# Up-projection of token blocks 1 and 2 by seven block products instead of eight, with the weight sums formed in block 0

## The chip, the cores and the metric

One Trainium2 chip; the same program runs on its 8 cores, each on its own data (one prompt stream and four sample streams a core). Nothing is exchanged between cores. The time is the device time of the slowest core, in microseconds (us).

## The reference

A hybrid layer: token mixers on x, then a post-norm and a gated feed-forward part. What matters here is its last part, per token row of 1024 values:

```python
h = layer_norm(DEEPNORM_ALPHA * x + m @ w_o, ln1_g, ln1_b)
a, b = jnp.split(h @ w_up, 2, axis=-1)        # w_up: 1024 x 5632, so a and b have 2816 columns
y = layer_norm(DEEPNORM_ALPHA * h + (jax.nn.silu(a) * b) @ w_down, ln2_g, ln2_b)
```

A core has 2304 tokens. The matmuls run in bf16 with fp32 sums.

## The kernel before

The 2304 tokens are taken in three blocks s = 0, 1, 2 of TS = 768 (six tiles t of 128, two chunks ci of CW = 384). Each block goes through the mixers (QK, V, G, O, U, CV), the merge (M), the output projection (OUT), the transposes of h (HT), the up-projection (UP) and the down-projection (DN). One generator, steps(), yields the order of all work as tuples. Each engine has its own program that walks through this one list in order and issues what is its own; semaphores tie them together. So the place of a step in steps() is its place in the queue of every engine that has a part in it.

Plan walks the same list once to hand out the eight PSUM banks (take and give; a bank is reused in the order in which it was given back), four scratch pieces, and the 12 places of 4 KB per partition that hold weight blocks. A weight block is 128 x 2048; POOL's DMA queue loads it from fp32 in DRAM into bf16, as soon as a place is free, in the order of weight_blocks(), so about 12 blocks ahead. made(g) is the semaphore of TensorE's end of a group, taken(g) that of its reader having emptied the bank.

The up-projection: w_up is held as blocks ("UA", jp) for a and ("UB", jp) for b, jp = 0 to 10, each all 1024 rows x 256 columns. A step ("UP", s, j, ci, name) is one half block j = 2 jp or 2 jp + 1 and one chunk ci: eight matmuls (L856), weights 128x128 against hT of 128x384. ACT writes Silu of UA's bank to a scratch piece (L965); DVE multiplies UB's bank by it into zT[j], in bf16 (L1168). The first NEARLY = 6 values of j run ci = 0 between the OUT and HT steps and ci = 1 after them, with ln1(t) on DVE behind each (a 1024-wide operation, L1059, that finishes h in fp32). DN(t, nh) then runs 22 matmuls over all j for tile t (L865). DVE adds its result to h (L1175); fin norms and stores y.

OUT(t, nh) is eight matmuls over the rows of mT (L839) and waits, in front of the first, for the last of the merges of its chunk (L1138). POOL's own work is small: 128x1 operations for the norms (L1230, L1246, L1249) and the issue of the weight loads (L1222). SP's queue carries all other loads and stores and the DMA transposes.

Of the kernel before, what the change touches and what calls it, by code (L numbers as in the profile page):

```python
# [164 lines left out]


def steps():
# [1239 lines left out]
```

## Time and profile before

| | |
|---|---|
| median of the runs | 1604.39 us |
| lowest, highest of 3 | 1598.63, 1673.48 us |
| profiled execution | 1608.41 us |
| span of its slowest core (core 3) | 1607.4 us |
| spans of the eight cores | 1592.8 to 1607.4 us |
| PE busy | 1566.2 us, 97% |
| DVE busy | 823.9 us, 51% |
| ACT busy | 428.9 us, 27% |
| POOL busy | 253.6 us, 16% |
| DMA moved | 207.42 MB |

Busy time is summed over the instructions of an engine. A matmul's own duration (326 ns for 384 columns) overlaps with the next one's; the step from one to the next is what it costs. In rows of the timeline the first number is the start and the second the duration; what stands in brackets is the idle time ahead and what ended it. An "x3" joins instructions that follow each other.

### The profile page before, as it was taken

What the parts mean: (1) busy time and instruction counts of PE and PEld (TensorE: products, weight loads), DVE (VectorE), ACT (ScalarE), POOL (GpSimd) and SP (SyncE); (2) the same over time, 40 slices, a digit from 0 to 9 for tenths busy, and PEclk for the clock granted to TensorE, in tenths of its full rate; (3) what the DMA queues carried; (4) which work ended last, traced back from release to release, by engine and by line L of the source; (5) the groups of instructions that cost most, each with busy time, mean ns of one, the idle gap of its engine ahead of it and who ended that gap; (6) DMA issues with size and microseconds to landing.
All of it is one profiled execution on the core that took longest, in us unless ns stands there. A gap on an engine that the chain in (4) does not pass through costs nothing.

```text
span 1607.4 us, 26730 instructions; the slowest of 8 cores (1592.8 to 1607.4 us)
## 1 busy us (share of the span) xinstructions
PE 1566.2 (97%) x9118; PEld 866.1 (54%) x9118; DVE 823.9 (51%) x1528; ACT 428.9 (27%) x857; POOL 253.6 (16%) x468
## 2 busy tenths in 40 slices
PE   5999999999999999979999999999999999999997
PEld 2555566655664455545665566544555566556654
DVE  3566672266223756657424732266666842473226
ACT  1555411112110055542111211004555211121100
POOL 1122210112001312211100211022222210021101
PEclk9999999999999999999999999999999999999999
DMA  9996696569863599999654995359999865468521
GB/s 185 150 116 98 97 200 104 83 117 171 162 105 55 126 198 188 115 88 191 120 110 82 166 185 103 56 108 191 142 157 186 166 136 112 82 129 158 101 44 79
DMA packets 87779, 207.42 MB, mean 129 GB/s; under 512 B 32992, under 2 KB 34656, under 8 KB 87648
## 3 DMA queue, kind: packets, MB, share of 16 engines
q0 software_dynamic: 40752, 149.70, 57.3%
q1 hardware_dynamic: 46320, 54.96, 19.2%
q8 instruction: 78, 1.28, 0.3%
q10 hardware_dynamic: 576, 1.05, 0.2%
q14 instruction: 53, 0.43, 0.1%
HBM read 329.11 MB, written 19.96 MB: 217 GB/s over the span
## 4 chain that ended last, share of the span: by engine, by line
PE 95%; DMA 1%; DVE 1%; issue 1%; POOL 0%; DVEq 0%; ACTq 0%; POOLq 0%
PE P L856 21%; PE P L744 15%; PE P L805 12%; PE P L828 12%; PE P L865 9%; PE P L817 8%; PE P L723 8%; PE P L839 4%; PE P L796 2%; PE P L778 2%; PE P L768 1%; DMA sb_xT<-xT 1%; PE P L733 1%; DMA sb_RA<-wb 1%; PE P L846 1%
## 5 line engine op out<-in xcount | busy, mean ns | idle before, releaser
L856 PE MATMUL P<-sb_R,sb_W 128*128 128x384 bf16 x2112 | 345.7, 326 | 0.0
L856 PEld LDWEIGHTS P<-sb_R,sb_W 128*128 128x128 bf16 x2112 | 206.3, 98 | 136.0 <-issue 0.6
L1222 POOL DMA_DIRECT2D sb_W<-wb x278 | 152.9, 554 | 760.2 <-PE P L856 287.0
L744 PE MATMUL P<-sb_W,sb_xT 128*128 128x512 bf16 x1104 | 255.0, 379 | 0.0
L805 PE MATMUL P<-sb_xT,sb_W 128*128 128x384 bf16 x1152 | 197.7, 328 | 11.2 <-issue 11.2
L744 PEld LDWEIGHTS P<-sb_W,sb_xT 128*128 128x128 bf16 x1104 | 106.7, 98 | 125.2 <-issue 2.8
L723 PE MATMUL P<-sb_xT,sb_W 128*128 128x384 bf16 x768 | 143.7, 333 | 16.8 <-ACT sb_xT L892 12.3
L805 PEld LDWEIGHTS P<-sb_xT,sb_W 128*128 128x128 bf16 x1152 | 112.0, 98 | 87.5 <-issue 14.1
L1134 DVE TENSOR_TENSOR sb_scr<-P,sb_scr 128x384 f32<-128x384 f32 x96 | 53.5, 558 | 197.1 <-PE P L817 165.6
L965 ACT ACTIVATE sb_scr<-P 128x384 f32<-128x384 f32 x132 | 64.7, 490 | 265.1 <-PE P L856 265.1
L828 PE MATMUL P<-sb_xT,sb_W 128*128 128x384 bf16 x768 | 133.1, 326 | 0.0
L817 PE MATMUL P<-sb_RA,sb_W 128*128 128x384 bf16 x768 | 132.7, 326 | 0.0
L957 ACT ACTIVATE sb_scr<-P 128x384 f32<-128x384 f32 x96 | 46.8, 490 | 268.0 <-DVE sb_mT L1138 210.4
L1076 DVE TENSOR_TENSOR sb_sTm<-P,sb_maskt 128x128 bf16<-128x128 f32 x72 | 20.9, 291 | 177.5 <-PE P L760 177.5
L723 PEld LDWEIGHTS P<-sb_xT,sb_W 128*128 128x128 bf16 x768 | 73.4, 99 | 67.9 <-issue 23.7
L828 PEld LDWEIGHTS P<-sb_xT,sb_W 128*128 128x128 bf16 x768 | 75.2, 98 | 50.3
L817 PEld LDWEIGHTS P<-sb_RA,sb_W 128*128 128x128 bf16 x768 | 75.1, 98 | 50.3
L897 ACT ACTIVATE sb_hset<-P 128x512 bf16<-128x512 f32 x72 | 42.9, 596 | 203.1 <-PE P L744 178.8
L940 ACT ACTIVATE sb_Sbf<-sb_St 128x512 bf16<-128x512 f32 x104 | 63.8, 630 | 77.2 <-DVE sb_St L1099 71.3
L1099 DVE SCALAR_TENSOR_TENSOR sb_St<-sb_St,P 128x512 f32<-128x512 f32 x120 | 77.0, 683 | 0.2 <-issue 0.2
L1168 DVE TENSOR_TENSOR sb_mT<-P,sb_scr 128x384 bf16<-128x384 f32 x48 | 26.8, 557 | 98.0 <-PE P L856 98.0
L1230 POOL TENSOR_TENSOR sb_stat<-sb_stat,sb_ucar 128x1 f32<-128x1 f32 x36 | 37.7, 1046 | 242.9 <-DVE sb_stat L1053 242.9
(101 smaller groups left out, 1728.0 us busy)
## 6 DMA issues: line engine op xcount, KB each, us to landing
sb_W<-wb POOLq DMA_DIRECT2D x278, 512.0 KB, 10.3
sb_xres<-xp SPq DMA_DIRECT2D x16, 512.0 KB, 12.0
sb_xres<-sret SPq DMA_DIRECT2D x16, 512.0 KB, 10.7
ss_o<-sb_xres SPq DMA_DIRECT2D x16, 512.0 KB, 23.6
yp<-sb_RA SPq DMA_DIRECT2D x15, 512.0 KB, 3.8
sb_lnp<-lnp SPq DMA_DIRECT2D x12, 512.0 KB, 11.3
sb_xT<-xT POOLq DMA_DIRECT2D x5, 768.0 KB, 13.1
sb_cst<-cs SPq DMA_DIRECT2D x6, 384.0 KB, 12.7
```

What stands on the lines that cost most here:

```text
L723: mm = pe.do.matmul(ps[:, 0:CW], wk(kc, hf * 128, hf * 128 + 128), xT[ci](kc), start=(kc == 0), stop=(kc == 7))
L744: mm = pe.do.matmul(ps[:, :], xT[chunk(t)](4 * kh + i, *xcols(t)), wk(i), start=(kh == 0 and i == 0), stop=(kh == 1 and i == 3))
L805: mm = pe.do.matmul(ps[:, 0:CW], wk(kc, c % 2 * 128, c % 2 * 128 + 128), xT[ci](kc), start=(kc == 0), stop=(kc == 7))
L817: mm = pe.do.matmul(ps[:, 0:CW], wk(i, c % 2 * 128, c % 2 * 128 + 128), goT[ci](8 * kh + i), start=(kh == 0 and i == 0), stop=(kh == 1 and ...
L828: mm = pe.do.matmul(ps[:, 0:CW], wk(kc, c % 2 * 128, c % 2 * 128 + 128), cvT(kc, ci * CW, ci * CW + CW) if name == "CO" else xT[ci](kc), s ...
L839: mm = pe.do.matmul(ps[:, :], mT(4 * kh + i, t * 128, t * 128 + 128), wk(i), start=(kh == 0 and i == 0), stop=(kh == 1 and i == 3))
L856: mm = pe.do.matmul(ps[:, 0:CW], wk(kc, j % 2 * 128, j % 2 * 128 + 128), hT(kc, ci * CW, ci * CW + CW), start=(kc == 0), stop=(kc == 7))
L865: mm = pe.do.matmul(ps[:, :], zT[j](0, t * 128, t * 128 + 128), wv(s, key, 4)(row), start=(i == 0), stop=(i == NJ - 1))
L940: act.do.activation(out=Sbf(a + hf), in_=St(2 * h + hf), func=AF.Copy).then_inc(*state_cast.up((s, h, t + 1)))
L965: act.do.activation(out=into_scratch(st), in_=P[plan.bank[st]][:, 0:CW], func=AF.Silu).then_inc(free[plan.bank[st]], 1)
L1099: dve.do.scalar_tensor_tensor(out=St(a), in0=St(a), scalar=float(cdec[0, h]), in1=P[plan.bank[g]][:, :], op0=ALU.mult, op1=ALU.add).then_i ...
L1222: pool.do.dma_start(out=View(WR, place * 4096, 1, 2048, BF16)(0), in_=w_d[BLK[key]]).then_inc(*w_in[place].up((s, key)))
```

## The change

For blocks 1 and 2 and jp = 3 to 10, the product of a 1024 x 256 weight block with h of 768 tokens is split into quarters (two halves of the rows, two of the columns; two chunks of tokens) and formed with Strassen's seven products in place of eight. Each product is four matmuls (step "SM").

- The seven weight matrices of each block (sums, differences, two plain copies) are formed on DVE in block 0 (step "WC", one per j from 6 on, mix_weights), in two staging areas, and stored from there by SP's queue in bf16 to a DRAM tensor su. In blocks 1 and 2 SP's queue loads them as blocks "SU" of four products each: 28 a block, where 16 blocks UA and UB were loaded.
- The five sums of quarters of h are formed on DVE (step "HC", mix_h) in the NEARLY steps of blocks 1 and 2; ln1 moves from there to behind the pairs jp.
- ACT copies products 1, 3 and 2 out of PSUM to fp32 in SBUF. POOL forms 3-2 and 1+3-2. DVE adds products 5, 4, 6 and 7 from PSUM (step "SC", combine), POOL subtracts in between; for UA, ACT applies Silu; for UB, DVE multiplies each quarter by its gate into zT.
- OUT waits for each merge just ahead of the matmul that reads it.
- The reload of an UA or UB place of block 0 waits for its mix too. The first writes of block 1 into head 0's buffers, which the staging areas share, wait for the last stores.

```diff
+SEVEN = 7
+PRODUCTS = (1, 3, 2, 6, 7, 5, 4)
+QUARTER = {7: (0, 0), 5: (0, 1), 4: (1, 0), 6: (1, 1)}
+QUARTER_IN = {6: 0, 4: 1, 5: 2, 7: 3}
+JP0 = NEARLY // 2
...
-            yield ("ln1", s, j)
-        yield ("ldln", s, 1)
-        for j in range(NEARLY, NJ):
-            for ci in range(2):
-                yield ("UP", s, j, ci, "UA")
-                yield ("UP", s, j, ci, "UB")
+            if s == 0:
+                yield ("ln1", s, j)
+            elif j < 5:
+                yield ("HC", s, j)
+        if s == 0:
+            yield ("ldln", s, 1)
+            for j in range(NEARLY, NJ):
+                for ci in range(2):
+                    yield ("UP", s, j, ci, "UA")
+                    if ci == 0:
+                        yield ("WC", j // 2, "UA" if j % 2 == 0 else "UB")
+                    yield ("UP", s, j, ci, "UB")
+        else:
+            for jp in range(JP0, NJ // 2):
+                for name in ("UA", "UB"):
+                    for m in range(SEVEN):
+                        yield ("SM", s, jp, name, m)
+                    yield ("SC", s, jp, name)
+                if jp - JP0 < NT:
+                    yield ("ln1", s, jp - JP0)
+                if jp - JP0 == NT - 1:
+                    yield ("ldln", s, 1)
...
+        elif k == "SM":
+            s, jp, name, m = a
+            self.take(st)
+            if PRODUCTS[m] in (1, 2, 3):
+                self.give(st)
+            return [(s, ("SU", unit(jp, name, m) // 4))]
+        elif k == "SC":
+            for n in (5, 4, 6, 7):
+                self.give(("SM", *a, PRODUCTS.index(n)))
...
+        kept = {("UA", 0): [View(EX, 1536 * i, 1, CW, F32)(0) for i in range(3)] + [View(OG_, 0, 1, CW, F32)(0)],
+                ("UA", 1): [View(XR, 3072 + 1536 * i, 1, CW, F32)(0) for i in range(3)] + [View(SBF, 0, 1, CW, F32)(0)],
+                ("UB", 0): [scr(i, 0, CW) for i in range(4)]}
+        stage = [[View(SET[0], 0, 7, 512, BF16)], [View(SET[0], 7168, 5, 512, BF16), View(GG, 0, 2, 512, BF16)]]
...
                 elif k == "OUT":
                     _, s, t, nh = st
-                    pe.wait_ge(*merged.ev((s, 7, chunk(t))))
                     ps = bank(st)
                     for kh in range(2):
                         pe.wait_ge(*loaded(s, ("O", nh, kh)))
                         wk = wv(s, ("O", nh, kh), 4)
                         for i in range(4):
+                            pe.wait_ge(*merged.ev((s, 4 * kh + i, chunk(t))))
...
+                elif k == "SM":
+                    _, s, jp, name, m = st
+                    n = PRODUCTS[m]
...
+                    i = unit(jp, name, m)
+                    pe.wait_ge(*loaded(s, ("SU", i // 4)))
+                    wk = wv(s, ("SU", i // 4), 16)
+                    ps = bank(st)
+                    for kc in range(4):
+                        right = hmix[n](kc) if n in hmix else hT(kc, 0, CW) if n == 2 else hT(4 + kc, CW, TS)
+                        mm = pe.do.matmul(ps[:, 0:CW], wk(4 * (i % 4) + kc), right, start=(kc == 0), stop=(kc == 3))
...
+                elif k == "SM":
+                    _, s, jp, name, m = st
+                    n = PRODUCTS[m]
+                    if n in (1, 3, 2):
...
+                        act.do.activation(out=keep_in(jp, name)[n - 1], in_=P[plan.bank[st]][:, 0:CW], func=AF.Copy).then_inc(free[plan.bank[st]], 1)
+                        if name == "UB" and n == 2:
+                            for i in (6, 4, 5, 7):
+                                c = keep_in(jp, "UA")[QUARTER_IN[i]]
+                                act.wait_ge(*taken(product(s, jp, "UA", i)))
...
+                                act.do.activation(out=c, in_=c, func=AF.Silu).then_inc(*silued.up((s, jp, i)))
...
+            def mix_weights(jp, name):
...
+                if i >= 2:
+                    dve.wait_ge(*stored[i % 2].ev(i - 2))
+                else:
+                    dve.wait_ge(*taken(("HT", 0, NT - 1)))
+                for m, n in enumerate(PRODUCTS):
...
+                    if r is None:
+                        mix = dve.do.tensor_copy(out=out, in_=l)
+                    else:
+                        mix = dve.do.tensor_tensor(out=out, in0=l, in1=r, op=op)
+                mix.then_inc(*weights_mixed.up(i))
...
+            def combine(s, jp, name):
+
+                keep = keep_in(jp, name)
+                gates = keep_in(jp, "UA")
+
+                def add(n, kept):
+
+                    g = product(s, jp, name, n)
+                    dve.wait_ge(*made(g))
+                    dve.do.tensor_tensor(out=keep[QUARTER_IN[n]], in0=P[plan.bank[g]][:, 0:CW], in1=kept, op=ALU.add).then_inc(free[plan.bank[g]], 1)
+
+                def gate(n):
+                    j, ci = QUARTER[n]
+                    dve.wait_ge(*silued.ev((s, jp, n)))
+                    dve.wait_ge(*taken(product(s, jp, name, n)))
+                    dve.do.tensor_tensor(out=zT[2 * jp + j](0, ci * CW, ci * CW + CW), in0=keep[QUARTER_IN[n]], in1=gates[QUARTER_IN[n]],
+                                         op=ALU.mult).then_inc(*gated_up.up((s, jp, n)))
+
+                dve.wait_ge(*apart.ev((s, jp, name, "3-2")))
+                for n in (5, 4):
+                    dve.wait_ge(*taken(product(s, jp, name, n - 2)))
+                    add(n, keep[n - 3])
+                    if name == "UB":
+                        gate(n)
+                dve.wait_ge(*apart.ev((s, jp, name, "1+3-2")))
+                add(6, keep[3])
+                if name == "UA":
+                    dve.wait_ge(*taken(product(s, jp, name, 4)))
+                    dve.wait_ge(*taken(product(s, jp, name, 6)))
+                    dve.do.tensor_tensor(out=keep[3], in0=keep[3], in1=keep[1], op=ALU.add).then_inc(*gathered.up((s, jp)))
+                else:
+                    gate(6)
+                dve.wait_ge(*apart.ev((s, jp, name, "1+4-5")))
+                add(7, keep[3])
+                if name == "UB":
+                    gate(7)
...
+                elif k == "SM" and PRODUCTS[st[4]] == 2:
+                    _, s, jp, name, m = st
+                    x1, x2, x3, d = keep_in(jp, name)
+                    for n in (1, 3, 2):
+                        pool.wait_ge(*taken(product(s, jp, name, n)))
+                    pool.do.tensor_tensor(out=d, in0=x3, in1=x2, op=ALU.subtract).then_inc(*apart.up((s, jp, name, "3-2")))
+                    pool.wait_ge(*apart.ev((s, jp, name, "3-2")))
+                    pool.do.tensor_tensor(out=d, in0=x1, in1=d, op=ALU.add).then_inc(*apart.up((s, jp, name, "1+3-2")))
+                elif k == "SC":
+                    _, s, jp, name = st
+                    c22, c21, c12, d = keep_in(jp, name)
+                    for n in (5, 4, 6):
+                        pool.wait_ge(*taken(product(s, jp, name, n)))
+                    if name == "UA":
+                        pool.wait_ge(*gathered.ev((s, jp)))
+                    else:
+                        pool.do.tensor_tensor(out=d, in0=d, in1=c21, op=ALU.add).then_inc(*apart.up((s, jp, name, "1+3+4")))
+                        pool.wait_ge(*apart.ev((s, jp, name, "1+3+4")))
+                    pool.do.tensor_tensor(out=d, in0=d, in1=c12, op=ALU.subtract).then_inc(*apart.up((s, jp, name, "1+4-5")))
...
+            def load_mixed(step):
+
+                for s, key in plan.loads.get(step, []):
+                    if key[0] == "SU":
+                        place = plan.slot[s, key]
+                        sp.wait_ge(*made(plan.slot_before[s, key]))
...
+                        sp.do.dma_start(out=View(WR, place * 4096, 1, 2048, BF16)(0), in_=su_d[:, 2048 * key[1]:2048 * key[1] + 2048]).then_inc(su_in[place].sem, 16)
```

## Rows read from the trace of the kernel before

**Rows 1.** The cores: span and mean granted clock.

```profile
core 3: 1607.4 us, clock 0.994
```

**Rows 2.** The page, part 1: busy time, share of the span, instructions.

```profile
PE 1566.2 (97%) x9118; PEld 866.1 (54%) x9118; DVE 823.9 (51%) x1528; ACT 428.9 (27%) x857; POOL 253.6 (16%) x468
```

**Rows 3.** The chain in order of time: start us, us, what.

```profile
916.91 102.70 PE P L856 x632
...
1055.45 4.75 PE P L865 x22
```

**Rows 4.** The timeline of PE, then of DVE, around OUT(3, 0) and T(5) of block 1.

```profile
892.46 1.89 PE L839 MATMUL P<-sb_W,sb_mT 128*128 128x512 bf16 x8 [1.58 <-DVE sb_mT L1138]
...
916.30 0.61 PE L846 MATMUL P<-sb_idb,sb_gg 128*128 128x128 bf16 x8
...
913.11 1.28 DVE L1059 SCALAR_TENSOR_TENSOR sb_gg<-sb_RA,sb_stat,sb_lnp 128x1024 bf16<-128x1024 f32 x1 [0.18 <-DVE sb_RA L1056]
```

**Rows 5.** Groups by line and shape: what xcount, busy us, mean ns, idle before.

```profile
L965 ACT ACTIVATE sb_scr<-P 128x384 f32<-128x384 f32 x132 | 64.7, 490 | 265.1 <-PE P L856 265.1
...
L1168 DVE TENSOR_TENSOR sb_mT<-P,sb_scr 128x384 bf16<-128x384 f32 x48 | 26.8, 557 | 98.0 <-PE P L856 98.0
...
L1222 POOL DMA_DIRECT2D sb_W<-wb x278 | 152.9, 554 | 760.2 <-PE P L856 287.0 <-PE P L828 203.6 <-PE P L805 127.0
...
L1230 POOL TENSOR_TENSOR sb_stat<-sb_stat,sb_ucar 128x1 f32<-128x1 f32 x36 | 37.7, 1046 | 242.9 <-DVE sb_stat L1053 242.9
L1246 POOL TENSOR_SCALAR sb_stat<-sb_stat,sb_vec 128x1 f32<-128x1 f32 x72 | 20.4, 283 | 325.9 <-ACT sb_junk L926 325.9
...
L1053 DVE TENSOR_SCALAR sb_stat<-sb_stat 128x1 f32<-128x1 f32 x36 | 5.6, 154 | 3.8
```

**Rows 6.** The timeline of DVE in block 0's down-projection: independent and dependent steps.

```profile
533.91 1.28 DVE L1059 SCALAR_TENSOR_TENSOR sb_RA<-sb_RA,sb_stat,sb_lnp 128x1024 f32<-128x1024 f32 x1 [0.17 <-DVE sb_RA L1056]
535.11 0.55 DVE L982 TENSOR_TENSOR sb_scr<-P,sb_cst 128x384 f32<-128x384 f32 x1
535.58 0.55 DVE L983 TENSOR_TENSOR sb_scr<-P,sb_cst 128x384 f32<-128x384 f32 x1
...
536.51 0.55 DVE L986 TENSOR_TENSOR sb_scr<-P,sb_cst 128x384 f32<-128x384 f32 x1
537.16 0.56 DVE L988 TENSOR_TENSOR sb_hset<-sb_scr 128x384 bf16<-128x384 f32 x1
```

**Rows 7.** The timeline of DVE, then POOL, at 532 us.

```profile
532.38 0.15 DVE L1053 TENSOR_SCALAR sb_stat<-sb_stat 128x1 f32<-128x1 f32 x1
532.46 1.28 DVE L1056 SCALAR_TENSOR_TENSOR sb_RA<-sb_RA,sb_stat,sb_lnp 128x1024 f32<-128x1024 f32 x1
...
532.68 1.46 POOL L1230 TENSOR_TENSOR sb_stat<-sb_stat,sb_ucar 128x1 f32<-128x1 f32 x1 [4.55 <-DVE sb_stat L1053]
```

**Rows 8.** The timeline of DVE, then POOL, at 911 us.

```profile
911.18 0.56 DVE L1168 TENSOR_TENSOR sb_hset<-P,sb_scr 128x384 bf16<-128x384 f32 x1
...
911.31 0.56 POOL L1230 TENSOR_TENSOR sb_stat<-sb_stat,sb_ucar 128x1 f32<-128x1 f32 x1 [2.77 <-DVE sb_stat L1053]
```

**Rows 9.** The page, part 6: DMA issues, KB each, us to landing.

```profile
ss_o<-sb_xres SPq DMA_DIRECT2D x16, 512.0 KB, 23.6
yp<-sb_RA SPq DMA_DIRECT2D x15, 512.0 KB, 3.8
```

**Rows 10.** Windows: busy of PE, PEld, DVE, ACT, POOL, then PEclk, DMA share, GB/s.

```profile
397.50:440.00 42.50, 42.50 (x263) 25.58 (x262) 11.66 (x19) 7.85 (x16) 4.30 (x8) 1.00 0.94 171
440.00:482.00 42.00, 42.00 (x261) 25.30 (x259) 9.11 (x17) 7.85 (x16) 4.30 (x8) 1.00 0.60 101
...
482.00:520.00 38.00, 38.00 (x184) 17.85 (x183) 11.37 (x19) 0.49 (x1) 4.29 (x8) 1.00 0.29 48
...
1580.00:1590.00 10.00, 10.00 (x49) 4.52 (x47) 8.36 (x13) 0.00 (x0) 2.91 (x2) 1.00 0.27 107
```

**Rows 11.** A window of the same view, block 1's head 3.

```profile
712.00:725.00 13.00, 1.79 (x11) 0.80 (x10) 2.84 (x8) 1.23 (x4) 1.60 (x3) 0.76 0.55 20
```

More of the change, by code:

```diff
@@ L314, in __init__ @@
         self.piece = [None] * 4
-        queue = [(s, key) for s in range(NST) for key in blocks]
-        left = {(s, key): {"V": 6, "G": 6, "O": 6, "D": 6}.get(key[0], 4) for s in range(NST) for key in blocks}
+        quarters = [("SU", i) for i in range(NSU)]
+        keys = [list(blocks)]
+        for s in range(1, NST):
+            keys.append([key for key in blocks if not (key[0] in ("UA", "UB") and key[1] >= JP0)])
+            at = keys[s].index(("D", 0))
+            keys[s][at:at] = quarters
+        queue = [(s, key) for s in range(NST) for key in keys[s]]
+        left = {(s, key): {"V": 6, "G": 6, "O": 6, "D": 6}.get(key[0], 4) for s, key in queue}
         for s in range(NST):
@@ L327, in load @@
                 self.slot[block] = place
+                key = block[1][0]
+                if block != (0, ("K", 0)):
+                    turns[place, key == "SU"] = turns.get((place, key == "SU"), 0) + 1
+                    self.slot_turn[block] = turns[place, key == "SU"]
                 self.slot_before[block] = emptied[place]
@@ L651, in build_program @@
         sp_out = landing("sp")
+        su_in = [landing(f"su{i}") for i in range(NWB)]
+        stored = [landing(f"stored{i}") for i in range(2)]
         cs_out, cp_out = landing("cs_o"), landing("cp_o")
@@ L895, in scalar_program @@
                     _, s, h, t = g
+                    if (s, h) == (1, 0):
+                        for i in range(2):
+                            act.wait_ge(*stored[i].ev("last"))
                     act.wait_ge(*made(g))
@@ L978, in rope @@
                 dst = (kT if w == "K" else qT)[h % 2]
+                if (s, h) == (1, 0):
+                    for i in range(2):
+                        dve.wait_ge(*stored[i].ev("last"))
                 r = [piece(("rope", s, h, w, ci, i)) for i in range(4)]
@@ new lines, in mix_h @@
+            def mix_h(s, i):
+                n, a, b, op = ((1, 0, 3, ALU.add), (3, 1, 3, ALU.subtract), (6, 0, 1, ALU.add), (7, 2, 3, ALU.add), (4, 2, 0, ALU.subtract))[i]
+                (va, ra, ca), (vb, rb, cb) = quarter[a], quarter[b]
+                for t in range(NT):
+                    dve.wait_ge(*taken(("HT", s, t)))
+                dve.do.tensor_tensor(out=hmix[n].full, in0=va(ra, ca, ca + CW), in1=vb(rb, cb, cb + CW), op=op).then_inc(*h_mixed.up((s, n)))
+            def combine(s, jp, name):
[29 more added lines that the diff above has]
+                    gate(7)
```

78 lines of the change are left out of this document (74 added, 4 removed).

## The prediction

> **What bounds the kernel now.** I read the cores first: the profile is of the slowest core, 1607.4 us, with TensorE at a granted clock of 0.994 of its 2.4 GHz level, so the clock explains nothing [rows 1]. Then the busy shares: PE 97%, DVE 51%, ACT 27%, POOL 16% [rows 2]. The chain in order of time says the same stage by stage: the up-projection behind the transposes is one unbroken piece of 632 matmuls in 102.70 us, 0.1625 us each, and the down-projection follows with 22 matmuls in 4.75 us, 0.216 each [rows 3]. TensorE alone sets the time, so a matmul less is time less, as long as the other four engines keep up with the shorter stage.
>
> **The matmuls removed.** Per pair jp, the up-projection issues 2 names x 2 halves x 2 chunks x 8 = 64 matmuls of 128x384; seven products of four make 2 x 28 = 56. Eight pairs in each of blocks 1 and 2: 128 fewer, 128 x 0.1625 = 20.8 us. That is the ceiling of the gain of this part. TensorE's time for a pair falls from 10.4 to 9.1 us.
>
> **OUT's finer wait.** In each block TensorE idles 1.58 us in front of OUT(3, 0) for the last merge [rows 4]. Seven of the eight matmuls need only earlier merges (7 x 0.216 = 1.5 us), so they move into the hole. What is late next could be the transposes: T(5) starts at 916.30 and its operand, the DVE write at 913.11 of 1.28 us, ended at 914.39 [rows 4], 1.9 us of slack, more than 1.5. I take 3 x 1.5 = -4.5 us; bounds 0 and -4.8.
>
> **What DVE and POOL get in blocks 1 and 2.** Each product must leave its bank. ACT copies products 1, 3, 2 (six per pair), and applies Silu to four sums: ten operations of about 0.49 us [rows 5], 4.9 us of 9.1, no bound. DVE, per pair: eight adds out of PSUM, one gather, four gates, 13 instructions of 128x384, and in six of eight pairs the ln1 that is moved here out of the NEARLY steps. POOL: 3-2, 1+3-2, 1+4-5 for UA and the same with 1+3+4 for UB, seven tensor_tensor. Steps of DVE from start to start are 0.47 us where the next does not depend on it, 0.65 us where it waits for the result (536.51 to 537.16), 1.20 us for a 1024-wide one [rows 6]. By work alone DVE needs 13 x 0.47 + 1.20 = 7.3 us, under 9.1. But the two engines take turns, and DVE runs in order, so I follow one pair.
>
> The POOL operation on 128x384 is not in the trace. Its nearest rows: a 128x1 tensor_scalar of 0.283 us [rows 5] and a 128x1 tensor_tensor of 0.56 us [rows 8]. DVE's 128x1 tensor_scalar is 0.154 us, so POOL takes 0.283 / 0.154 = 1.84 times DVE's time for the same form, and 1.84 x 0.557 = 1.02 us. Below, no less than DVE's own 0.56; above, POOL's longest run of a 128x1 (1.46 us [rows 7]) plus DVE's 0.40 for the elements, 1.9 us. I take 1.02. A result of DVE starts POOL 0.15 us after its end (532.53 to 532.68 [rows 7]), and DVE itself 0.10 after (537.06 to 537.16 [rows 6]); I take 0.15 for every result that POOL waits for and 0.10 for every one that DVE waits for. The Trainium skill (GPSIMD Engine Reference, Performance versus the Vector engine) gives 4497 ns for a tensor_tensor of 2048 fp32 elements, against 2293 on VectorE; scaled to 384 that is an estimate of 1.0 to 1.1 us. By that the sum would stay as it is.
>
> Start at the UA gather, time 0. Gather ends 0.56; POOL 1+4-5 from 0.71 to 1.73; DVE, idle till then, adds product 7 at 1.83. POOL's UB differences: 1.73 to 2.75 and 2.90 to 3.92. DVE: add 5 at 2.85, gate 3.50, add 4 3.97, gate 4.62, add 6 5.09, ends 5.65; gate 6 at 5.74. POOL 5.80 to 6.82 and 6.97 to 7.99. DVE: add 7 at 8.09, gate 8.74, ln1 9.21, next add 5 10.41, add 4 10.88, add 6 11.35, next gather 12.00. So one pair takes 12.0 us (10.9 without ln1, where POOL's next difference is the later one), against 9.1 us of TensorE. The eight banks cannot hide this: TensorE's product 7 of a unit needs add 5 of the unit before.
>
> **Contention.** POOL's 128x1 tensor_tensor takes 0.56 us at 911.31, beside a DVE gate that reads PSUM and one SBUF tile, but 1.46 us at 532.68, and ends 0.40 us after the DVE instruction of 532.46, which reads two SBUF tiles, ended [rows 7, 8]. The mean of the L1230 line, 1046 ns [rows 5], lies between the two. So the two wait for each other where both read SBUF. The four gates, the gather and ln1 read two SBUF tiles, and all POOL sums do. Put in: gate 5 waits for POOL (3.92 for 3.50), POOL's 1+3+4 waits for gate 6, (6.72 for 5.80), gate 7 waits for POOL's next difference (9.93), POOL's following one waits for ln1, which ends at 11.68, and runs to 12.70; add 6 at 12.80, gather 13.45. A pair takes 13.45 us, 12.3 without ln1. The Trainium skill (SBUF — State Buffer, the part on engine ports and contention) says that a VectorE instruction with two SBUF inputs and a GpSimd instruction that reads SBUF exclude each other for a whole instruction. By this rule the pair is 13.45, without it 12.0. The trace agrees for POOL waiting; that DVE waits too no row here shows.
>
> **The stage.** Count from the first unit of jp 3. Before: 512 x 0.1625 = 83.2 us, and 20 down matmuls, 4.3 us, until the last z of chunk 0 is read: 87.5. After: the first gather comes at about 5.8 (product 5 made at 3.9, product 4 at 4.55, then add 5, add 4, add 6). Seven pairs follow, six with ln1, and the last gate. With contention: 5.8 + 6 x 13.45 + 12.3 + 10.2 = 109.0; without: 5.8 + 72 + 10.9 + 9.3 = 98.0. This last gate is the z that the 21st matmul of the first DN needs, so only the 4.3 us of DN cover it. Two blocks: 2 x 21.5 = +43.0 us with contention, 2 x 10.5 = +21.0 without; the 20.8 us of matmuls are inside these.
>
> **Queues.** SU loads sit on SP's queue, 28 a block of 0.5 MB in bf16, in place of 16 loads that read 1 MB; SP's waits before them (ldx, next) are on work that is over by then, and ldln comes behind the last of them. POOL still issues the D blocks and the next K and Q: 12 in the second half of the stage, 0.55 us each [rows 5]. Five of them fall in front of a POOL sum on the chain: 2 x 5 x 0.55 = +5.5 us; bounds 0 and 13.
>
> **Block 0.** Seven mixes of 128x512 per unit, one unit per 5.2 us of TensorE. Bounds: 0.15 us each (DVE's 128x1 [rows 5]) and 0.60 (between the steps for 384 and 1024 [rows 6]): 1.1 to 4.2 us; with two gates, 0.94, DVE fits in 5.2, barely at the upper end. The Trainium skill (VectorE: DVE Perf Modes, The perf-mode tier table) gives tensor_tensor on bf16 in SBUF twice the rate of fp32: an estimate of 0.34 us each, and the sum would be the same. The stores: 16 of 0.92 MB. A lone y store of 0.5 MB lands in 3.8 us [rows 9], and the window with only such stores moves 107 GB/s at a share of 0.27, about 396 GB/s [rows 10]: 2.3 us of all 16 DMA engines each, 37 us in all. The stage already has 0.94 x 42.5 + 0.60 x 42 = 65 us of its 84.5 [rows 10]; 102 don't fit, but the 38 us behind it run at 0.29 [rows 10]. DVE waits for the store two units back, so a store has about 7.4 us. Alone it takes 5; interleaved I take 7 to 8 and charge 0, since the eight banks and 4.3 us of DN cover the rest. If that cover is gone the price is the third rival. mix_h puts at most 1.8 us (1.5 x 1.20 for 1536 elements) in ln1's place, 1.20; with the gate's 0.47 that fits the 2.6 us of a step: 0.
>
> **Sum.** 43.0 + 5.5 - 4.5 = +44 on the profiled execution's own 1608.4 us (span 1607.4 and 1 us around it): 1652.4. That execution is 4.0 us above the median of the runs shown, 1604.4; on the median's scale 1648.
>
> **Rivals.** *Turns without mutual exclusion*: 21.0 + 5.5 - 4.5 = +22, 1626. For it: no row shows DVE waiting for POOL. Against: POOL's 1.46. *POOL is quick and TensorE stays the bound* (the other side): at 0.56 us a pair takes 12.0 - 4 x 0.46 = 10.2 us, 9.1 without ln1, the last gate comes at 5.8 + 61.2 + 9.1 + 7.5 = 83.6, 3.9 earlier than now: -7.8 - 4.5 = -12, 1592; the floor with all matmuls gained is 1604.4 - 20.8 - 4.5 = 1579. It decides below a POOL sum of about 0.76 us without contention, 0.42 with it. Against it: the 0.28 that 128x1 costs already. *Stores bound block 0*: an ss_o store of 0.5 MB lands in 23.6 us at the median where the queues are full [rows 9]. At 12 us a unit takes (3 + 12) / 2 = 7.5 us, 16 x 2.3 = 37, less 4.3 of cover and some of the banks: +25, 1673. *The PE clock*: where TensorE stood still for 11.2 of 13 us, the granted clock was 0.76 [rows 11]. With a third of each pair idle it may fall; at 1.2 GHz 56 matmuls take 18.2 us and TensorE would bound again, above 1690.
>
> **How the numbers follow.** Forecast 0.43; without exclusion 0.25; quick POOL 0.16; stores 0.12; clock, or a POOL sum near its upper bound (4 x 0.88 x 16 = +56), 0.04. Two per cent (32 us) is about what a measurement of this kernel tells from no change. Slower by more: forecast, stores, clock, less what of the forecast ends below 1636: 0.56. Within: 0.43. Faster by over 2% needs 1572, below the floor: 0.01. The range reaches from the quick POOL's 1592 to 1680, past the stores; the likeliest one's own is 1630 to 1668.
>
> **What would show it.** Right: in the up-projection of blocks 1 and 2 TensorE idle 3 to 5 us per pair, released by DVE; POOL sums of 1.0 us or more; DVE waiting on POOL four times a pair; a pair of 12 to 13.5 us; the hole at OUT(3, 0) gone; block 0's stage still 102.7 us. Wrong: POOL sums under 0.76 us, PE busy throughout with pairs of 9.1 us, or DVE in block 0 waiting for stores.

## The result and the profile after

| | before | after |
|---|---|---|
| median of the first comparison | 1601.5 us | 1666.1 us |
| profiled execution's span, slowest core | 1607.4 us | 1662.5 us |
| ratio, 95% interval | 1 | 1.0393 [1.0346, 1.044] |
| DVE busy | 823.9 us | 950.6 us |
| POOL busy | 253.6 us | 354.7 us |

In some executions the cores of a die ran at a lower granted clock; the ratios and the experiments' times leave those out, the two medians of the table do not. The change costs 3.9%, about 63 us. Forecast were 1648, +44 us, in a range of 1592 to 1680.

The busy shares (the page of the kernel after, part 1) answer to [rows 2]: TensorE is busy for 10 us less in a span 55 us longer (20.8 us of matmuls were removed; a matmul ahead of a wait counts its whole 0.33 us, and some ran at a lower clock, as told below).

```profile
PE 1556.2 (94%) x8905; PEld 852.1 (51%) x8990; DVE 950.6 (57%) x1794; ACT 477.1 (29%) x953; POOL 354.7 (21%) x548
```

The stages, by the timeline of TensorE: T(5) (the eight transposes into hT's last tile) and the first matmul that reads the last z of chunk 0 (sb_xres) in block 1, then the same matmul in block 0. Before, T(5) stood at 916.30 [rows 4] and that matmul at 1023.77, 107.5 us later, as in all three blocks. The timeline of TensorE before:

```profile
1023.77 0.59 PE L865 MATMUL P<-sb_W,sb_xres 128*128 128x512 bf16 x2
```

And T(5) of block 1 in the kernel after:

```profile
924.17 0.61 PE L928 MATMUL P<-sb_idb,sb_gg 128*128 128x128 bf16 x8
```

Here is that matmul in block 1, by the same timeline; the first line is the start of the down-projection, where TensorE already waits for UA's add 7 (the addition of product 7):

```profile
1046.77 1.67 PE L962 MATMUL P<-sb_W,sb_hset 128*128 128x512 bf16 x7 [1.45 <-DVE sb_Sbf L1223]
...
1053.99 1.01 PE L962 MATMUL P<-sb_W,sb_xres 128*128 128x512 bf16 x2 [2.96 <-DVE sb_xres L1229]
```

And in block 0, again TensorE's timeline:

```profile
502.51 0.38 PE L962 MATMUL P<-sb_W,sb_xres 128*128 128x512 bf16 x1
508.33 0.58 PE L962 MATMUL P<-sb_W,sb_xres 128*128 128x512 bf16 x1 [5.44 <-DVE sb_xres L1358]
508.71 3.62 PE L962 MATMUL P<-sb_W,sb_hset 128*128 128x512 bf16 x8
```

924.17 to 1053.99 is 129.8 us, 22.3 more than before, and block 2 has the same 129.8: +44.6 together. From block 0's T(5) at 379.03 to block 1's at 924.17 are 545.1 us; before, on a core without the 11.2 us hole in head 3, 522.4. With 1.5 us saved at OUT that is +24 for block 0 (+22.5 on another core, so 23.5 is taken; over the eight cores it is 16 to 24). 44.6 + 23.5, less the 4.5 forecast for OUT, is 63.6: the whole of it.

**Blocks 1 and 2.** The timeline of DVE in one pair of block 1, in the kernel after (time, duration, engine, line, operation; in brackets the wait ahead of it):

```profile
985.29 0.56 DVE L1223 TENSOR_TENSOR sb_scr<-P,sb_scr 128x384 f32<-128x384 f32 x1 [2.16 <-POOL sb_scr L1474]
985.95 0.56 DVE L1229 TENSOR_TENSOR sb_ub<-sb_scr,sb_og 128x384 bf16<-128x384 f32 x1
986.42 2.02 DVE L1183 SCALAR_TENSOR_TENSOR sb_RA<-sb_RA,sb_stat,sb_lnp 128x1024 f32<-128x1024 f32 x1
988.37 1.01 DVE L1223 TENSOR_TENSOR sb_xres<-P,sb_xres 128x384 f32<-128x384 f32 x2
...
989.94 0.56 DVE L1243 TENSOR_TENSOR sb_Sbf<-sb_Sbf,sb_xres 128x384 f32<-128x384 f32 x1
991.82 0.56 DVE L1223 TENSOR_TENSOR sb_Sbf<-P,sb_Sbf 128x384 f32<-128x384 f32 x1 [1.31 <-POOL sb_Sbf L1474]
992.84 0.56 DVE L1223 TENSOR_TENSOR sb_scr<-P,sb_scr 128x384 f32<-128x384 f32 x1 [0.47 <-POOL sb_scr L1461]
...
998.57 0.56 DVE L1223 TENSOR_TENSOR sb_scr<-P,sb_scr 128x384 f32<-128x384 f32 x1 [2.16 <-POOL sb_scr L1474]
```

POOL's timeline of the same time:

```profile
984.12 0.99 POOL L1474 TENSOR_TENSOR sb_scr<-sb_scr 128x384 f32<-128x384 f32 x1
985.07 0.99 POOL L1461 TENSOR_TENSOR sb_Sbf<-sb_xres 128x384 f32<-128x384 f32 x1
986.21 1.15 POOL L1463 TENSOR_TENSOR sb_Sbf<-sb_xres,sb_Sbf 128x384 f32<-128x384 f32 x1
990.65 1.00 POOL L1474 TENSOR_TENSOR sb_Sbf<-sb_Sbf,sb_xres 128x384 f32<-128x384 f32 x1 [3.29 <-DVE sb_Sbf L1243]
991.60 0.99 POOL L1461 TENSOR_TENSOR sb_scr<-sb_scr 128x384 f32<-128x384 f32 x1
992.74 1.00 POOL L1463 TENSOR_TENSOR sb_scr<-sb_scr 128x384 f32<-128x384 f32 x1
995.89 1.37 POOL L1472 TENSOR_TENSOR sb_scr<-sb_scr 128x384 f32<-128x384 f32 x1 [2.16 <-DVE sb_scr L1223]
997.41 0.99 POOL L1474 TENSOR_TENSOR sb_scr<-sb_scr 128x384 f32<-128x384 f32 x1
```

And TensorE's, the two groups that had to wait:

```profile
985.99 1.46 PE L953 MATMUL P<-sb_hset,sb_W 128*128 128x384 bf16 x8 [2.05 <-DVE sb_scr L1223]
...
992.52 1.46 PE L953 MATMUL P<-sb_hset,sb_W 128*128 128x384 bf16 x8 [1.35 <-DVE sb_Sbf L1223]
```

A pair is UA and UB of one jp. L1474 is 1+4-5, L1461 3-2, L1463 1+3-2, L1472 1+3+4; L1223 are the adds, L1243 the gather (the sum of two quarters that UA needs), L1229 the gates, L1183 ln1. From add 7 to add 7 (985.29 to 998.57) a pair takes 13.28 us; forecast were 13.45. DVE waits for POOL four times, 1.31 + 0.47 + 2.16 us and once inside ln1. TensorE waits 2.05 and 1.35 us at the banks that DVE frees late. POOL's sums take 1.00 us, except where they start beside a DVE instruction with two inputs in SBUF: 1+3+4 takes 1.37 (it started at 995.89, beside gate 6 of 995.85), and 1+3-2 takes 1.15 beside ln1 (986.21). And ln1 takes 2.02 us, where [rows 6] had 1.28: POOL's 1+3-2 was under way until 987.36, on other tiles than ln1's. So DVE waits too, and the wait stands inside the instruction's own duration, not as idle time.

**Block 0.** The timeline of DVE in block 0's up-projection, with two rows of TensorE (L1204 is the first mix of a group, L1358 the gates):

```profile
442.44 0.42 DVE L1204 TENSOR_TENSOR sb_hset<-sb_W 128x512 bf16<-128x512 bf16 x1 [5.04 <-DMA su<-sb_gg]
...
444.53 1.02 DVE L1358 TENSOR_TENSOR sb_ub<-P,sb_scr 128x384 bf16<-128x384 f32 x2
...
447.16 0.42 DVE L1204 TENSOR_TENSOR sb_hset<-sb_W 128x512 bf16<-128x512 bf16 x1 [1.62 <-DMA su<-sb_hset]
...
455.32 0.43 DVE L1204 TENSOR_TENSOR sb_hset<-sb_W 128x512 bf16<-128x512 bf16 x1 [5.05 <-DMA su<-sb_gg]
...
457.40 1.01 DVE L1358 TENSOR_TENSOR sb_mT<-P,sb_scr 128x384 bf16<-128x384 f32 x2
...
445.23 10.56 PE L938 MATMUL P<-sb_R,sb_W 128*128 128x384 bf16 x64 [1.13 <-DVE sb_ub L1358]
...
458.10 12.24 PE L938 MATMUL P<-sb_R,sb_W 128*128 128x384 bf16 x64 [2.31 <-DVE sb_mT L1358]
459.30 0.42 DVE L1204 TENSOR_TENSOR sb_hset<-sb_W 128x512 bf16<-128x512 bf16 x1 [0.88 <-DMA su<-sb_hset]
...
468.66 0.42 DVE L1204 TENSOR_TENSOR sb_hset<-sb_W 128x512 bf16<-128x512 bf16 x1 [6.26 <-DMA su<-sb_gg]
```

The seven mixes take 2.0 us (DVE's bf16 tensor_tensor is 0.42 us for 512 columns, 0.34 from start to start), but DVE waits 5.05 and 6.26 us for the store two units back (0.88 and 1.62 in between). Two units take 444.53 to 457.40, 12.87 us for 10.4 of matmuls; TensorE waits 2.31 us at 458.10, and the 64 matmuls behind that wait take 12.24 us, where the 64 at 445.23 took 10.56: the granted clock was 0.87 from 458.10 to 471.40. Why DVE waits, the windows show. They are of core 2, with the columns of [rows 10]: the stage of block 1 first, then that of block 0, where [rows 10] had shares of 0.94 and 0.60; now the DMA engines are full throughout.

```profile
944.00:1055.00 111.00, 81.56 (x472) 44.67 (x472) 69.50 (x111) 39.63 (x80) 65.58 (x68) 0.99 0.64 151
...
397.00:508.00 111.00, 94.14 (x546) 53.88 (x544) 52.20 (x147) 16.21 (x33) 8.97 (x17) 0.96 0.98 229
```

The DMA issues (the page after, part 6) have the stores; the columns are the count, the size of one and the median from issue to landing:

```profile
su<-sb_hset SPq DMA_DIRECT2D x8, 896.0 KB, 10.3
```

These eight stores land after 10.3 us at the median, where 7 to 8 were taken; those of the other staging area go in two parts, which take 4.0 and 10.2.

### The profile page after: what moved, and what is told of

Its sections match the earlier page's. It is cut to its first block, busy times and chain, and to the rows that moved or that the text cites. A ratio compares the mean times of both kernels' runs of the same rounds, so it can differ in the third digit from the quotient of the medians.

```text
span 1662.5 us, 27800 instructions; the slowest of 8 cores (1649.8 to 1662.5 us)
## 1 busy us (share of the span) xinstructions
PE 1556.2 (94%) x8905; PEld 852.1 (51%) x8990; DVE 950.6 (57%) x1794; ACT 477.1 (29%) x953; POOL 354.7 (21%) x548
## 3 DMA queue, kind: packets, MB, share of 16 engines
q8 instruction: 78, 1.28, 0.3%
## 4 chain that ended last, share of the span: by engine, by line
PE 78%; DVE 7%; DMA 6%; issue 4%; POOL 4%; DVEq 0%; SPq 0%; POOLq 0%; ACT 0%; ACTq 0%
PE P L826 14%; PE P L887 11%; PE P L910 11%; PE P L962 8%; PE P L899 8%; PE P L805 7%; PE P L938 6%; DMA su<-sb_gg 5%; PE P L921 4%; DVE sb_scr L1223 2%; PE P L878 2%; PE P L860 2%; POOL sb_scr L1472 1%; POOL sb_scr L1461 1%; POOL sb_scr L1474 1%
## 5 line engine op out<-in xcount | busy, mean ns | idle before, releaser
L1420 POOL DMA_DIRECT2D sb_W<-wb x246 | 135.8, 558 | 593.9 <-PE P L910 203.5
L826 PE MATMUL P<-sb_W,sb_xT 128*128 128x512 bf16 x1076 | 251.6, 379 | 1.5 <-issue 0.4
L938 PE MATMUL P<-sb_R,sb_W 128*128 128x384 bf16 x1088 | 183.6, 330 | 11.7 <-DVE sb_ub L1358 6.4
L938 PEld LDWEIGHTS P<-sb_R,sb_W 128*128 128x128 bf16 x1088 | 106.7, 99 | 85.2 <-issue 18.0
L953 PE MATMUL P<-sb_hset,sb_W 128*128 128x384 bf16 x512 | 95.5, 325 | 50.4 <-DVE sb_scr L1223 29.3
L1057 ACT ACTIVATE sb_scr<-P 128x384 f32<-128x384 f32 x96 | 46.8, 491 | 268.0 <-DVE sb_mT L1328 211.0
L953 PEld LDWEIGHTS P<-sb_hset,sb_W 128*128 128x128 bf16 x512 | 47.3, 97 | 92.3 <-issue 64.0
L1444 POOL TENSOR_SCALAR sb_stat<-sb_stat,sb_vec 128x1 f32<-128x1 f32 x72 | 20.7, 287 | 313.2 <-ACT sb_junk L1026 313.2
## 6 DMA issues: line engine op xcount, KB each, us to landing
sb_xres<-sret SPq DMA_DIRECT2D x16, 512.0 KB, 11.5
su<-sb_hset SPq DMA_DIRECT2D x8, 896.0 KB, 10.3
```

The lines of the kernel that those rows point to most:

```text
L826: mm = pe.do.matmul(ps[:, :], xT[chunk(t)](4 * kh + i, *xcols(t)), wk(i), start=(kh == 0 and i == 0), stop=(kh == 1 and i == 3))
L938: mm = pe.do.matmul(ps[:, 0:CW], wk(kc, j % 2 * 128, j % 2 * 128 + 128), hT(kc, ci * CW, ci * CW + CW), start=(kc == 0), stop=(kc == 7))
L953: mm = pe.do.matmul(ps[:, 0:CW], wk(4 * (i % 4) + kc), right, start=(kc == 0), stop=(kc == 3))
L1420: pool.do.dma_start(out=View(WR, place * 4096, 1, 2048, BF16)(0), in_=w_d[BLK[key]]).then_inc(w_in[place].sem, 16)
```

## The experiments

Diffs are against the changed kernel unless said otherwise. "Stretch" is T(5) to the matmul on the last z of chunk 0: 107.5 us before, 129.8 after, in blocks 1 and 2. All ratios are to the kernel before.

**e1: POOL's sums on one column.**

```diff
-pool.do.tensor_tensor(out=d, in0=x3, in1=x2, op=ALU.subtract)
+pool.do.tensor_tensor(out=d[:, 0:1], in0=x3[:, 0:1], in1=x2[:, 0:1], op=ALU.subtract)
...
-pool.do.tensor_tensor(out=d, in0=d, in1=c12, op=ALU.subtract)
+pool.do.tensor_tensor(out=d[:, 0:1], in0=d[:, 0:1], in1=c12[:, 0:1], op=ALU.subtract)
```

The other two places are cut in the same way.

> The changed kernel with POOL's seven sums per pair cut to one column of 384 (that part of the computation is left out; every wait and order is kept). Theory (DVE and POOL take turns, four POOL sums stand in each pair's chain, and both exclude each other where both read two or more SBUF tiles): a sum falls from 1.00 us to 0.3 to 0.55, the pair from 13.28 to 9.5 to 10.5 us, the up-projection of blocks 1 and 2 gives back 20 to 25 us each: 1.008 to 1.015 of the kernel before. Rival (DVE's 13 to 14 instructions and their waits set the pair, whatever POOL does): pair above 12, ratio above 1.03.

1606.9 us against 1597.4, a ratio of 1.006, from one run, so without an interval. The groups of POOL in 944 to 1030 us:

```profile
L1472 POOL TENSOR_TENSOR sb_scr<-sb_scr 128x1 f32<-128x1 f32 x8 | 4.5, 562 | 20.2 <-DVE sb_scr L1223 20.2
...
L1461 POOL TENSOR_TENSOR sb_scr<-sb_scr 128x1 f32<-128x1 f32 x8 | 1.5, 192 | 0.8 <-ACT sb_scr L1077 0.6
...
L1463 POOL TENSOR_TENSOR sb_scr<-sb_scr 128x1 f32<-128x1 f32 x8 | 1.5, 190 | 1.4 <-POOL sb_scr L1461 0.4
```

A sum is 0.19 us, less than expected, where nothing holds it up; 1+3+4 (L1472), which starts beside gate 6, takes 0.56 for the same one column. A pair takes 9.54 us (add 7 to add 7) and the stretch 101.3, 28.5 less than in the change. All instructions of DVE, ACT and TensorE and all handovers are still there: the length of POOL's sums, and what it holds up, is the whole loss of blocks 1 and 2. The rival (DVE alone sets the pair) falls.

**e2: ln1 back in the NEARLY steps.**

```diff
-            elif j < 5:
-                yield ("HC", s, j)
+            else:
+                yield ("ln1", s, j)
+                if j < 5:
+                    yield ("HC", s, j)
...
-                if jp - JP0 < NT:
-                    yield ("ln1", s, jp - JP0)
```

> The changed kernel with ln1 put back into the NEARLY steps, in front of mix_h. Theory with mutual exclusion: ln1 takes 1.95 us from start to start in the changed kernel, not 1.20, so the six pairs of a block get 1.9 us shorter (13.28 to about 11.4), -23 us: 1.024 to 1.027 of before. Rival (turns alone): 1.1 to 1.2 us a pair, -14 us: 1.031. In the NEARLY steps DVE has 0.47 + 1.20 + 0.87 = 2.54 us for 2.60 of TensorE: nothing lost there.

1.0294 [1.0174, 1.0415]; a pair 11.56 us (990.27 to 1001.83, gate 7 to gate 7), the stretch 120.5 and 118.4 us on one core, 121.1 and 119.1 on another, 9 to 11 less than in the change. By what was expected, turns alone give 7 a block, exclusion 11.5: the pair says exclusion (-1.72 of -1.9). The ratio is a little above what was expected, with an interval that holds both.

**e3: gates with one SBUF input**, on top of e2. The gates leave out the additions: they multiply the bare product out of PSUM.

```diff
-dve.do.tensor_tensor(out=zT[...], in0=keep[QUARTER_IN[n]], in1=gates[QUARTER_IN[n]], op=ALU.mult).then_inc(*gated_up.up((s, jp, n)))
+dve.do.tensor_tensor(out=zT[...], in0=P[plan.bank[g]][:, 0:CW], in1=gates[QUARTER_IN[n]], op=ALU.mult).then_inc(free[plan.bank[g]], 1)
```

> As e2, and the four gates of a pair read the product from its PSUM bank instead of the sum from SBUF, so that they have one SBUF input (z is then wrong in value: the gate multiplies the bare product; the bank is given back by the gate, not by the add). Same instructions, same waits. Theory with mutual exclusion: gates 5, 6 and 7 no longer hold up POOL or wait for it, 0.9 to 1.3 us less a pair than in e2, -14 to -20 us: 1.012 to 1.018. Rival (turns alone, an SBUF input more makes no difference): as e2, the gate stays 0.56 us and the POOL sum 1.00 in both.

1.0203 [1.0076, 1.033], and beside e2, run on the same chip, 1634.4 for 1649.0 us. The group of 1+3+4 of POOL in 944 to 1030 us, in e2 (count, then busy us and mean ns, then idle ahead of it):

```profile
L1472 POOL TENSOR_TENSOR sb_scr<-sb_scr 128x384 f32<-128x384 f32 x6 | 8.2, 1368 | 12.1 <-DVE sb_scr L1223 12.1
```

The same group in e3, where its line is 1474:

```profile
L1474 POOL TENSOR_TENSOR sb_scr<-sb_scr 128x384 f32<-128x384 f32 x7 | 6.9, 991 | 12.5 <-DVE sb_scr L1224 12.5
```

1+3+4 falls from 1368 to 991 ns: the DVE gate beside it no longer reads two SBUF tiles, and its place and length are as before. A pair takes 10.92 us (984.85 to 995.77), 0.64 less than in e2, the stretch 115.2 to 116.2, 2 to 5 less. Exclusion between DVE and POOL is shown: they do not run side by side where both read their inputs from SBUF, two on DVE's side. Its price for the gates was put too high (0.9 to 1.3 us), since gate 5 mostly misses POOL's sum. In 944 to 1039 us DVE is busy 58.3 and POOL 59.2 of 95 us: neither is full, they wait for each other.

**e4: the sums on DVE**, on top of e2.

```diff
-pool.do.tensor_tensor(out=d, in0=x3, in1=x2, op=ALU.subtract).then_inc(*apart.up((s, jp, name, "3-2")))
+dve.do.tensor_tensor(out=d, in0=x3, in1=x2, op=ALU.subtract).then_inc(*apart.up((s, jp, name, "3-2")))
...
-pool.do.tensor_tensor(out=d, in0=d, in1=c12, op=ALU.subtract).then_inc(*apart.up((s, jp, name, "1+4-5")))
+dve.do.tensor_tensor(out=d, in0=d, in1=keep[2], op=ALU.subtract).then_inc(*apart.up((s, jp, name, "1+4-5")))
```

All seven sums of a pair move so; DVE issues each where it waited for it.

> As e2, and DVE itself forms the seven sums that POOL formed, at the same places in its order. Theory: the cost of a sum in the chain is POOL's 1.00 us and two handovers; on DVE it is 0.47 to 0.65. Twenty DVE instructions, about nine of which wait for the one before: 20 x 0.47 + 9 x 0.18 = 11.0 us a pair, against 11.4 in e2: 1.022. Rival (POOL's help hides behind DVE, which is the bound): 7 x 0.56 us more a pair than e2, above 15 us, 1.06 or more.

1.0228 [1.0108, 1.0348]; a pair 11.63 us (985.86 to 997.49), where 11.0 were expected, the stretch 116.8. Seven more instructions on the engine that was to be relieved, and the stretch gets 2 to 4 us shorter than in e2. POOL's help is worth nothing here. Now DVE is the bound, busy 89.67 of 101 us, by the window of 944 to 1045 us (columns of [rows 10]):

```profile
944.00:1045.00 101.00, 84.27 (x499) 47.38 (x496) 89.67 (x168) 40.84 (x82) 6.50 (x12) 1.00 0.73 177
```

**e9: the sums split**, on top of e2: POOL keeps 3-2 and 1+3-2, DVE takes the three that wait for DVE's adds.

```diff
-                        pool.do.tensor_tensor(out=d, in0=d, in1=c21, op=ALU.add).then_inc(*apart.up((s, jp, name, "1+3+4")))
-                    pool.do.tensor_tensor(out=d, in0=d, in1=c12, op=ALU.subtract).then_inc(*apart.up((s, jp, name, "1+4-5")))
...
-                dve.wait_ge(*apart.ev((s, jp, name, "1+4-5")))
+                    dve.do.tensor_tensor(out=d, in0=d, in1=keep[1], op=ALU.add).then_inc(*joined.up((s, jp, name, "1+3+4")))
+                dve.do.tensor_tensor(out=d, in0=d, in1=keep[2], op=ALU.subtract).then_inc(*joined.up((s, jp, name, "1+4-5")))
+                dve.wait_ge(*joined.ev((s, jp, name, "1+4-5")))
```

> As the run with ln1 back in the NEARLY steps, and the sums are split: POOL keeps the four that need only ACT's copies (3-2 and 1+3-2 for UA and UB), DVE takes the three that its own adds wait for (1+4-5 twice, 1+3+4). Theory (the round trips DVE, POOL, DVE inside a pair are the price): DVE has 16 instructions, 16 x 0.47 + 8 x 0.18 = 9.0 us a pair, and POOL's four sums meet eight instructions with two SBUF inputs: 9.5 to 10.5 us a pair against 11.6 in both e2 and e4; from T(5) to the last z of chunk 0 about 105 us in place of 120.5 and 116.8; block 0 as in the change: 1.006 to 1.012. Rival (what counts is the sum of DVE's and POOL's work, since they exclude each other): 9.0 + 4 x 1.0, about 12.5 us a pair, 1.03.

1.0238 [1.02, 1.0276], a pair 11.34 us, the stretch 116 to 119: a miss. The timeline of DVE in e9:

```profile
987.00 0.56 DVE L1230 TENSOR_TENSOR sb_ub<-sb_scr,sb_og 128x384 bf16<-128x384 f32 x1
...
989.72 0.56 DVE L1253 TENSOR_TENSOR sb_Sbf<-sb_Sbf,sb_xres 128x384 f32<-128x384 f32 x1
...
994.88 1.35 DVE L1251 TENSOR_TENSOR sb_scr<-sb_scr 128x384 f32<-128x384 f32 x1
996.34 1.16 DVE L1253 TENSOR_TENSOR sb_scr<-sb_scr 128x384 f32<-128x384 f32 x1
...
998.34 0.56 DVE L1230 TENSOR_TENSOR sb_mT<-sb_scr,sb_Sbf 128x384 bf16<-128x384 f32 x1
```

And POOL's in e9:

```profile
994.43 1.39 POOL L1469 TENSOR_TENSOR sb_og<-sb_ex 128x384 f32<-128x384 f32 x1 [2.14 <-ACT sb_ex L1078]
995.96 1.12 POOL L1471 TENSOR_TENSOR sb_og<-sb_ex,sb_og 128x384 f32<-128x384 f32 x1
```

1+4-5 takes 0.56 us at 989.72 and 1.16 at 996.34; 1+3+4 takes 1.35. There POOL forms the next pair's differences, which start when ACT's copies come. The round trips are gone, and the exclusion took their place: the sums of both engines on SBUF tiles can't run side by side. Each of e2, e4 and e9 ends at 11.3 to 11.6 us a pair, above the 10.4 of eight products.

**e5: block 0's part alone.**

```diff
-        if s == 0:
+        if True:
...
-                    if ci == 0:
+                    if ci == 0 and s == 0:
```

> Only the part in block 0 of the change (mixes, stores, their waits) and OUT's finer waits; blocks 1 and 2 run their up-projection with eight products as before. Theory (the stores, at 0.9 MB per 5.2 us beside loads that fill the DMA engines, hold up DVE's mixes and so TensorE): +22 to +24 us in block 0, -4.5 us by OUT: 1.011 to 1.013 of before. Rival (block 0's part is covered, as the prediction charged it): 0.997.

1.0138 [1.0118, 1.0159]. Blocks 1 and 2 are at 107.5 us each, and block 0 loses all. TensorE's timeline in e5, behind block 0's up-projection, has 6.69 us of waiting for one z:

```profile
515.31 0.58 PE L957 MATMUL P<-sb_W,sb_xres 128*128 128x512 bf16 x1 [6.69 <-DVE sb_xres L1353]
```

**e6, e7: fewer bytes in the stores, with the mixes and waits kept.**

```diff
-in_=su_d[:, 2048 * key[1]:2048 * key[1] + 2048])
+in_=su_d[:, 2048 * (key[1] % 3):2048 * (key[1] % 3) + 2048])
...
-                    sp.do.dma_start(out=su_d[:, at:at + n], in_=part.flat).then_inc(*stored[i % 2].up(i))
+                    m = n if i < 2 else 64
+                    sp.do.dma_start(out=su_d[:, at:at + m], in_=part.flat[:, 0:m]).then_inc(*stored[i % 2].up(i))
```

That is e6; e7 stores four of each unit's seven parts, in one DMA:

```diff
-                for part in stage[i % 2]:
-                    n = part.flat.shape[1]
-                    sp.do.dma_start(out=su_d[:, at:at + n], in_=part.flat).then_inc(*stored[i % 2].up(i))
-                    at += n
+                sp.do.dma_start(out=su_d[:, 2048 * i:2048 * i + 2048], in_=stage[i % 2][0].flat[:, 0:2048]).then_inc(*stored[i % 2].up(i))
```

> The changed kernel, but stores of units 2 to 15 carry 64 of 3584 columns (blocks 1 and 2 read the first three SU blocks over and over: wrong weights, same loads). Mixes, waits and number of DMAs are as in the change. Theory (bytes on full DMA engines): the waits for stores go, block 0 gives back about 22 us: 1.025 to 1.028. Rival (DVE's seven mixes in front of the gate delay TensorE): no gain, 1.039.

> The changed kernel, but each unit stores four of its seven weight matrices, 0.5 MB in place of 0.9, one DMA a unit (blocks 1 and 2 read SU blocks modulo 16: wrong weights, same loads). Theory (bytes): the demand on the DMA engines in block 0's stage falls from 102 to about 86 us of its 84; landing in 5 to 6 us, of 8.7 us that a unit allows: 15 to 20 of the 22 us come back, 1.027 to 1.030. Rival (a fixed delay per store): at most 3 us come back.

1.0321 [1.0297, 1.0345] and 1.0319 [1.0285, 1.0352]. From block 0's T(5) to block 1's are 524.4 to 529.5 us (e6) and 521.9 to 525.3 (e7) over the eight cores, of 536.6 to 545.1 in the change and 520.8 with nothing lost (e11). From slowest core to slowest core 16 and 20 us come back. Both ratios lie above what was expected, but the bytes of the stores are the greater part of block 0's price. The waits of e6 in 397 to 508 us (us in total, times, longest):

```profile
DVE sb_hset L1204 <- DMA su<-sb_gg: 21.3, 6, 6.4
...
DVE sb_hset L1204 <- DMA su<-sb_hset: 12.3, 1, 12.3
```

12.3 us of it is one wait. The stores of its first two units are full, three DMAs that land in 19 to 24 us, beside loads that keep the DMA engines at 0.97 until 440 us. Even the small ones behind them land only after 5.2 to 7.5 us at the median; why, no run shows.

**e11 and e10: two units of sixteen**, on the change and on e9.

```diff
-                    if ci == 0:
+                    if ci == 0 and j < NEARLY + 2:
                         yield ("WC", j // 2, "UA" if j % 2 == 0 else "UB")
```

The other units are neither mixed nor stored, and the loads read the first two's.

> The change itself, with only two of the sixteen units formed and stored in block 0 (wrong weights, same loads). Theory (the costs of block 0 and of blocks 1 and 2 add): the 129.8 us from T(5) to the last z in blocks 1 and 2 stay to 0.5 us, block 0 gives back 14 to 20 us: 1.026 to 1.030. Rival (block 0's stores push work into block 1): block 1's stretch gets shorter too.

> As e9, and block 0 forms and stores only two of the sixteen units (the others are left out; blocks 1 and 2 read the first three SU blocks over and over: wrong weights, same loads). Theory: the first stores, which land late because the loads of the OUT stage are still under way, cost 2 to 8 us, the other fourteen units the rest: 8 to 18 us less than e9, 0.996 to 1.002. It shows what seven products would be worth if the weight sums came free. Rival (block 0's price is DVE's mixes, small): as e9.

e11: 1.0257 [1.0205, 1.0309]. Block 0 is at 107.5 us, all of its loss is back, and blocks 1 and 2 stay at 129 to 130: the two costs add up. The first units' late landing costs nothing by itself, since nobody waits for it there. e10: 1.0127 [1.0078, 1.0177], above what was expected, as e9 was. It is the best of the forms with whole sums, and would be 1.3% slower even if the weight sums came free.

**e8: OUT's waits alone, on the kernel before.**

```diff
-                    pe.wait_ge(*merged.ev((s, 7, chunk(t))))
...
+                            pe.wait_ge(*merged.ev((s, 4 * kh + i, chunk(t))))
```

> The kernel before with nothing but OUT's finer waits. Theory: the hole of 1.58 us in front of OUT(3, 0) goes in each block, and T(5)'s slack of 1.9 us is more than that: -4.5 us, 0.9972 of before. Rival (DVE, busy without a break from the merges to T(5), takes the time back at the transposes): 0 to -1 us, 0.9995 to 1.

0.9962 [0.9947, 0.9976], 1590.4 for 1596.5 us. The timeline of TensorE in e8, where [rows 4] had 1.58 us:

```profile
359.76 1.46 PE L828 MATMUL P<-sb_R,sb_W 128*128 128x384 bf16 x8
361.27 1.80 PE L839 MATMUL P<-sb_W,sb_mT 128*128 128x512 bf16 x7
```

361.27 is OUT(3, 0), without a wait. From the matmul on a block's last z to the next T(5) it takes 413.34 us where the kernel before took 414.94, so 1.6 us a block. This is the one version that is faster than both kernels, by 0.4%.

## Why the prediction was right or wrong

- **OUT.** -4.5 us forecast, -6.0 measured (the traces show 3 x 1.6 of it); the interval times 1597 is -3.8 to -8.5. T(5) did not wait, and the hole is gone.
- **POOL's sum**, 1.02 us by the ratio of POOL to DVE at 128x1: 1.00. The rival of a quick POOL falls with it; e1 shows that at 0.19 us the pair is 9.5 us, near TensorE's 9.1.
- **The turns and the pair.** 13.45 forecast, 13.28 measured, each wait where it was placed. The last z came 22.3 us late in each block, forecast 21.5 and 2.75 for POOL's DMA issues; that last term was too large, part of it fell in POOL's idle time.
- **Exclusion.** It was forecast with a chance of only 0.43, because no row of before showed DVE waiting for POOL. It does: ln1 2.02 for 1.28, and e3 takes the effect away with a PSUM operand.
- **Block 0: the step that failed.** "interleaved I take 7 to 8 and charge 0". A store landed in 10.3 us, a unit took 6.4 us for 5.2, as (3 + L) / 2 gives at L = 9.8, and the loss was 22.5 to 24 us on the two cores read, nearly the third rival's +25. That nearness is in part luck: at 6.4 us a unit the rival's own sum is 16 x 1.2 less 4.3, 15 us. In the traces TensorE stands still for 12.5 to 18.5 us in block 0, by core, and its matmuls at the lower clock behind these waits add 3 to 6 us, which the sum had no term for. The prediction had the number that speaks against its 0: 102 us of DMA demand in a stage of 84.5. With two staging areas nothing can be put off into the quiet stage behind, so the overflow of 18 us had to appear as time, with the 38 us at a share of 0.29 out of reach; that it is the bytes, e6 and e7 show. DVE waiting for stores and a stage longer than 102.7 us were named as what would show the step wrong, and both came. +23.5 here, less the 3.9 by which blocks 1 and 2 cost less than the 48.5 forecast, is the whole 19.6 between +44 and +63.6.
- **The clock.** As a rival that bounds blocks 1 and 2 it did not come. On core 2 it was 0.99 in their stage; on other cores it fell to 0.91 in block 2's (core 3: 0.83 from 1510 to 1530), where matmuls behind TensorE's waits ran at half the rate, and the stretch is 129.8 us there too: the pairs wait for DVE and POOL anyhow. In block 0 and behind each stage, where TensorE sets the time, it did cost. On core 2 the granted clock was 0.80 from 424.90 to 433.50, behind a wait of 3.66 us, 0.87 behind the 2.31 at 458.10, and 0.51 from 508.30 to 514.00, behind the 5.44: the eight matmuls at 508.71 take 3.4 us for 1.7, at 1.2 GHz for 2.4. Together some 6 of that core's 24 us.

What stays open: why e6, with almost no bytes, is no faster than e7, and why its small stores land so late. Its first two units' full stores account for one wait of 12.3 us, but no run had them small too. Open as well is whether e9's collision would go with POOL's differences at another place, which wasn't tried.

## What to carry to other kernels

Seven products in place of eight save an eighth of TensorE's time for them and cost some twenty elementwise operations a pair; here they save TensorE 1.3 us of 10.4, and no arrangement tried with whole sums came below 10.9 a pair (e3). Before handing half of an elementwise chain to a second engine, write down the order in which each waits for the other: the pair's time is the length of that chain, not the larger of two busy times. And compare the bytes of a stage with what the DMA engines can move in it, buffers included: where two buffers tie a store to its producer, a demand over the stage's length came out as time here, however quiet the next stage was.
